# Lending 2048 columns of constants to one more expert unit

### Which function is being tuned?

```python
def first_block(x, ...):
    h = concatenate([meta, x])                       # 272 x 1024
    h = h + short_conv_mixer(rmsnorm(h), ...)        # layer 0
    h = h + hier_moe(rmsnorm(h), ...)                # expert stage 0
    shared = shared_kv_side(h, ...)                  # layer 1
    h = h + mla_mixer(rmsnorm(h), ..., *shared)
    h = h + hier_moe(rmsnorm(h), ...)                # expert stage 1
    return rmsnorm(h)[N_META:]

def hier_moe(xf, w_grp, w_exp, w_gate, w_up, w_down):    # 64 experts, two chosen for each token
    ...
    hh = silu(xb @ w_gate[e]) * (xb @ w_up[e])       # 1024 -> 256, for the tokens of expert e
    y += weight * (hh @ w_down[e])                   # 256 -> 1024
```

### What does the change do?

The constants from `reset` on (`reset`, `lev`, `cosm`, `sinm`, `rotm` and most of `cosn`) lie in 2048 neighbouring columns. These columns become the second place of unit 6, so `TWICE` is 6. In stage 0 the constants in those columns are not loaded at the start; in stage 1 they are overwritten once MLA's rotation is over. After each stage a transfer of 1 MB puts the constants there (`give_back`), and their readers wait for it. Three additions on VectorE that change the mask in `lev` move from the first expert stage to the second block's first layer.

```diff
-TWICE = 7
+TWICE = 6
...
+        borrowed = CONST_AT["reset"][0]
...
+            if odd and u == TWICE:
+                return consts[:, borrowed:borrowed + UNIT]
             if odd and u >= TWICE:
-                return x2_flat[:, 0:UNIT] if u == 10 else second_slots[:, 3 if u == 11 else u - TWICE, :]
+                return x2_flat[:, 0:UNIT] if u == 10 else second_slots[:, 3 if u == 11 else u - TWICE - 1, :]
...
+            def load_borrowed(layer):
+
+                sp.wait_ge(moe_sem[layer][f"landed{TWICE}"], 16)
+                sp.dma_start(expert_slot(TWICE, True), experts[layer, 1, TWICE]).then_inc(moe_sem[layer][f"landed{TWICE}"], 16)
+
+            def give_back(use):
+
+                sp.wait_ge(*use)
+                sp.dma_start(expert_slot(TWICE, True), consts_in[:, borrowed:borrowed + UNIT]).then_inc(const_in, 16)
...
                 sp.wait_ge(pr_done, 8 * layer + 8)
-                for u in range(TWICE, QU):
+                for u in range(TWICE + 1, QU):
...
-            sp.dma_start(consts[:, first_c:], consts_in[:, first_c:CONST_N]).then_inc(late_in, 16)
+            for at, end in ((first_c, borrowed), (borrowed + UNIT, CONST_N)):
+                sp.dma_start(consts[:, at:end], consts_in[:, at:end]).then_inc(late_in, 16)
...
+            load_borrowed(0)
             load_dense(*[(pr_done, 2 * u + 2) for u in range(4)])
-            load_experts(0)
+            back = load_experts(0)
             load_dense(*[(ml["a_done"], u + 1) for u in range(3)])
+            give_back(back)
             experts_first(1, range(RING, QU))
             load_dense(*[(ml["pj_done"], n) for n in (8, 14, 18, 23, 26)])
-            load_dense(*[(pr_done, 8 + 2 * u + 2) for u in range(4)])
-            load_experts(1)
+            load_dense((pr_done, 10))
+            sp.wait_ge(ml["q_ready"], 2)
+            load_borrowed(1)
+            load_dense(*[(pr_done, 8 + 2 * u + 2) for u in range(1, 4)])
+            back = load_experts(1)
...
+                    if layer == 0 and (what, n) == FIRST[PAIRS_OF_SLOTS - 1]:
+                        give_back(back)
...
                 t.next(ml["a_copied"])
+                t.next(const_in, 16)
                 mm(psum[:, 6, 0:T], C("rotm"), ml_kr, 0, 1).then_inc(ml["krot_done"], 1)
...
-                if layer == 0:
-                    lev = C("lev").rearrange("p (j t) -> p j t", j=7)
-                    for x in (lev[:, 4, :], lev[:, 5, :], C("ident")):
-                        tt(lev[:, MASK_OF[NEAR], :], lev[:, MASK_OF[NEAR], :], x, ALU.add)
...
                     bounds()
+                    t.next(const_in, 16)
+                    lev = C("lev").rearrange("p (j t) -> p j t", j=7)
+                    for x in (lev[:, 4, :], lev[:, 5, :], C("ident")):
+                        tt(lev[:, MASK_OF[NEAR], :], lev[:, MASK_OF[NEAR], :], x, ALU.add)
```

More of the change, by code:

```diff
@@ L290, in build @@
         second_slots = arena[:, 0:4 * UNIT].rearrange("p (s n) -> p s n", n=UNIT)
+        borrowed = CONST_AT["reset"][0]
+        assert borrowed + UNIT <= CONST_AT["sinn"][0]
         def expert_slot(u, odd=False):
+            if odd and u == TWICE:
+                return consts[:, borrowed:borrowed + UNIT]
             if odd and u >= TWICE:
-                return x2_flat[:, 0:UNIT] if u == 10 else second_slots[:, 3 if u == 11 else u - TWICE, :]
+                return x2_flat[:, 0:UNIT] if u == 10 else second_slots[:, 3 if u == 11 else u - TWICE - 1, :]
             if u < RING:
@@ L469, in load_experts @@
                         free_more[u - RING] = use
+                return m["used"], last * (2 * QU) + (3 * QU + TWICE + 1)
             load_dense(*[(cv_pe, 2 * u + 2) for u in range(PAIRS_OF_SLOTS)])
-            sp.dma_start(consts[:, first_c:], consts_in[:, first_c:CONST_N]).then_inc(late_in, 16)
+            for at, end in ((first_c, borrowed), (borrowed + UNIT, CONST_N)):
+                sp.dma_start(consts[:, at:end], consts_in[:, at:end]).then_inc(late_in, 16)
             sp.dma_start(whole_small, consts_in[:, CONST_N:]).then_inc(late_in, 16)
@@ L598, in residual @@
                 if layer == 0:
-                    t.next(late_in, 48)
+                    t.next(late_in, 64)
                     t.next(small_set, 4)
```

### What does the profiler show before the change?

How to read it: one execution, slowest core, us unless ns; L and a number is a source line. 1 busy time by engine, 2 the same in 40 slices (tenths; PEclk the granted TensorE clock), 3 DMA queues, 4 the chain that set the end, 5 groups by cost and what they waited for, 6 DMA issues and landing times.

```text
span 1832.3 us, 30962 instructions
## 1 busy us (share of the span) xinstructions
PE 1665.3 (91%) x12314; PEld 1199.3 (65%) x12314; DVE 831.7 (45%) x1503; ACT 648.6 (35%) x1169; POOL 62.9 (3%) x58
## 2 busy tenths in 40 slices
PE   8999788887879999978887878899999999999997
PEld 8995333342425869534242424499998989999897
DVE  5652121221214754322121212279866656886663
ACT  4432111111112643211111101166557645655763
POOL 1100000000001000000000000000001110000110
PEclk9999898888889999998888989999999999999999
DMA  8769999999999414999999999935542343554232
GB/s 311 241 263 414 422 422 421 421 422 422 421 421 418 163 64 158 415 422 422 421 421 421 422 421 421 409 116 169 177 162 93 99 155 126 173 170 155 93 116 92
DMA packets 89228, 526.48 MB, mean 287 GB/s; under 512 B 10032, under 2 KB 10288, under 8 KB 39728
## 3 DMA queue, kind: packets, MB, share of 16 engines
q1 hardware_dynamic: 89136, 525.19, 72.9%
HBM read 524.10 MB, written 1.05 MB: 287 GB/s over the span
## 4 chain that ended last, share of the span: by engine, by line
PE 59%; DMA 24%; SPq 8%; DVE 7%; ACT 2%; issue 1%; DVEq 0%
DMA arena<-experts 15%; PE banks L504 13%; PE banks L508 11%; PE banks L510 10%; PE banks L509 10%; DMA ring<-experts 9%; SPq L443 7%; PE banks L704 5%; PE banks L685 3%; PE banks L723 3%; DVE arena L1617 1%; DVE hT L1742 1%; DMA ring<-dense 1%; PE banks L565 1%; ACT arena L1456 1%
## 5 line engine op out<-in xcount | busy, mean ns | idle before, releaser
L508 PE MATMUL banks<-arena_parts,ring_parts 128*128 128x256 f32 (+1 forms) x1444 | 417.3, 289 | 7.3 <-ACT arena L1162 3.1
L510 PE MATMUL banks<-arena_parts,ring_parts 128*128 128x256 f32 (+1 forms) x1444 | 409.0, 283 | 0.0
L509 PE MATMUL banks<-arena_parts,ring_parts 128*128 128x256 f32 (+1 forms) x1444 | 408.4, 283 | 0.0
L504 PEld LDWEIGHTS banks<-arena 128*128 128x128 f32 (+1 forms) x2416 | 292.0, 191 | 56.1 <-issue 43.5
L704 PE MATMUL banks<-ring,arena 128*32 128x512 f32 x1536 | 232.5, 709 | 105.8 <-DMA ring<-experts 105.5
L504 PE MATMUL banks<-arena 128*128 128x128 f32 (+3 forms) x2416 | 325.2, 289 | 1.9 <-ACT arena L1162 1.4
L1162 ACT ACTIVATE arena<-banks 128x256 f32<-128x256 f32 (+9 forms) x366 | 156.7, 454 | 391.3 <-PE banks L716 153.3
L1597 DVE TENSOR_TENSOR ring_parts<-ring,ring_parts 128x1024 fp32r<-128x1024 f32 x204 | 245.2, 1236 | 100.1 <-ACT ring_parts L1162 88.3
L508 PEld LDWEIGHTS banks<-arena_parts,ring_parts 128*128 128x128 f32 x1444 | 272.5, 189 | 15.6 <-issue 7.9
L1162 ACT ACTIVATE ring_parts<-ring 128x1024 fp32r<-128x1024 f32 x208 | 215.8, 1057 | 176.5 <-DMA ring<-dense 176.0
L509 PEld LDWEIGHTS banks<-arena_parts,ring_parts 128*128 128x128 f32 x1444 | 272.8, 189 | 0.3
(11 more groups left out here) (223 smaller groups left out, 1570.3 us busy)
## 6 DMA issues: line engine op xcount, KB each, us to landing
ring<-experts SPq DMA_DIRECT2D x192, 1024.0 KB, 26.5
arena<-experts SPq DMA_DIRECT2D x160, 1024.0 KB, 22.1
ring<-dense SPq DMA_DIRECT2D x224, 512.0 KB, 4.8
at<-experts SPq DMA_DIRECT2D x16, 1024.0 KB, 24.0
x<-experts SPq DMA_DIRECT2D x16, 1024.0 KB, 22.5
consts<-consts_in SPq DMA_DIRECT2D x1, 1414.0 KB, 12.5
vecs<-vecs_in SPq DMA_DIRECT2D x1, 1125.5 KB, 14.5
hT<-h_in SPq DMA_DIRECT2D x2, 544.0 KB, 4.7
```

Of the source, the lines that this page charges most:

```text
L504: return pe.matmul(o, lhsT, rhs, start=(k == 0), stop=(k == n - 1))
L508: pe.matmul(o, lhsT[0], rhs[0], start=(k == 0), stop=False)
L509: pe.matmul(o, lhsT[0], rhs[1], start=False, stop=False)
L510: return pe.matmul(o, lhsT[1], rhs[0], start=False, stop=(k == n - 1))
```

### How fast was the old version?

| what | value |
|---|---|
| time, median of 3 runs (lowest to highest) | 1835.77 us (1835.57 to 1837.12) |
| the profiled execution: its time, its span | 1834.1 us, 1832.3 us |
| busy of the span: PE, PEld, DVE, ACT | 91%, 65%, 45%, 35% |
| read from HBM over the span | 524.10 MB, 287 GB/s |
| chain that ended last: PE, DMA, SPq | 59%, 24%, 8% |

### What was predicted before the run?

The prediction took transfers to bind both expert stages: 2.5 us saved in each, less one unit's matmuls, gives 1.5 us in stage 1 and 0.7 to 1.5 in stage 0, 2.2 to 3.0 in all; 1833.1 us, range 1830.5 to 1836.0.

### Faster or slower?

New time over old: 0.9968, so close to no change.

The changed kernel takes 1829.82 us (median of 11 runs, 1828.01 to 1832.59) against 1835.79 us for the kernel before in the same session (11 runs, 1833.25 to 1839.12). The ratio is 0.9968 with a 95% interval of 0.9960 to 0.9975: faster by 0.32%, some 6.0 us (4.6 to 7.3). The forecast was 1833.1 us, 2.7 us faster, and its range ended at 1830.5.

A forecast was written before the change was run, and what follows sets the result against it.

The forecast's parts named there:

- What sets the time: In both expert stages transfers bind at 419 GB/s; moving one 1 MB unit ahead ends each stage's stream 2.5 us earlier.
- The last wait: Two quads before a stage's end, TensorE's last wait for a transfer moves from unit 6 to unit 5, 2.5 us sooner.
- The hidden transfer: Ahead of the stages, the extra unit makes no dense unit late; returned constants travel in gaps, three VectorE additions are small.
- the whole 5 us: Both stages' full transfer saving could come through if the last wait moved elsewhere; the forecast otherwise had 2.2 to 3.0 us.
- the term behind the last wait: Three units multiplied instead of two after the wait: 0.96 us lost in stage 1, up to 1.82 us in stage 0.
- The strongest way to a slower end: Ahead of the stages, dense units come some 2.5 us late, stream gains nothing: about 1840 us; chance of slower 0.08.

### Why the gain was larger than forecast

**What sets the time.** The prediction said that the transfers bind in both expert stages, that one unit of 1 MB costs about 2.5 us of the stream, and that the change moves one unit of each stage into idle time ahead of it. This is the cause of the gain: unit 6 lies in its second place before the stage begins, and one transfer fewer stands in the full stream. With unit 6 lent in stage 0 alone the kernel is 0.17% faster, in stage 1 alone 0.14%, in both 0.32%; with all of the change but the lent place it keeps the time of before (ratio 0.9997, 0.9988 to 1.0006). Four traces of each stage without the place and three with it show what happens at the end of a stage (two of the kernels have idle matmuls put into MLA, outside the stages). Times are in us behind the stage's first gather, the 48 matmuls that collect the first tokens. The last wait is TensorE's last for a unit from HBM, and the gather behind it is the one for the stage's last quad:

| stage, unit 6 | last wait ends | from there to the next gather | whole stage, mean |
|---|---|---|---|
| 0, not lent | 416.3, 416.9, 417.6, 416.6 | 3.6, 3.4, 3.4, 3.6 | 455.5 |
| 0, lent | 413.8, 414.1, 413.8 | 4.4, 4.2, 2.7 | 452.8 |
| 1, not lent | 416.7, 416.5, 416.9, 416.5 | 1.9, 3.5, 1.9, 2.5 | 454.3 |
| 1, lent | 414.0, 414.1, 414.1 | 2.7, 3.2, 3.4 | 452.3 |

A whole stage is counted from its first gather to the first matmul of the norm behind it. Stage 0 is 2.7 us shorter and stage 1 2.0 us, 4.6 us in all, as the unrounded means add up; the interval of the timed gain begins there.

**The hidden transfer.** The prediction said that no dense unit (weights of the projections ahead of the stages) would come late by the extra megabyte, that the returned constants travel in gaps and that the moved additions are off the path. This held as far as it can be measured. With the late constants and the moved additions but no lent place the time did not move. Where the lent unit of stage 0 is transferred, at 75 us, the DMA share rose from 0.42 to 0.96, and TensorE was busy without a break from 60 to 120 us in both kernels. The lent unit of stage 1 was issued at 647 us, where the DMA share had been 0.01, and from 660 to 730 us TensorE had no break in either kernel.

**The last wait.** The prediction said that the last wait stands two quads (of four experts and 12 units each) before a stage's end, and that it would move from unit 6 to unit 5 and end 2.5 us sooner. It moved to unit 5 in all lent stages, and it ends 2.8 us sooner on the mean (416.8 against 414.0). The forecast let the whole 5 us through only if the wait moved elsewhere; it did not, and still more came through than the sum had.

**The step that failed: the term behind the last wait.** Behind the last wait three units are multiplied instead of two. For the extra one the prediction took off 0.96 us in stage 1 and 0.96 to 1.8 us in stage 0, from two rows of one execution. Measured over the traces, the stretch grew by 0.3 us in stage 0 and by 0.7 us in stage 1, from 3.0 to 3.4 us on the mean: 0.5 us per stage. From the spread of the values this mean is known to some 0.4 us, an estimate, so that a price near nothing is not excluded, and 0.96 us not firmly either; the 1.8 us is. A unit has no fixed price there: with one place less in the kernel before, a single unit stood behind the wait and took 1.5 and 1.9 us, so that the second unit costs about 1.3 us and the third 0.5.

The clock in that stretch is not the same in each execution. TensorE waits there about 1.4 us ahead of each unit, which it multiplies in 1.1 us, and then the granted clock drops from 2.4 to 1.2 GHz for several microseconds. Where it is low (0.50 of full speed), two units take 3.4 to 3.6 us, where it is high 1.9 us. Stage 1 of the kernel before was of the quick kind in its first trace (1.9 us); of the four stages 1 without the lent place, two were not (2.5 and 3.5 us). And a third unit can fall behind the low stretch. In stage 0 of the changed kernel, one microsecond to a row:

```profile
550.00:551.00 1.00, 1.00 (x9) 0.20 (x5) 0.00 (x0) 0.00 (x0) 0.00 (x0) 0.50 1.02 426
551.00:552.00 1.00, 1.00 (x12) 0.18 (x4) 0.00 (x0) 0.00 (x0) 0.00 (x0) 0.94 1.00 418
```

The clock rose just behind 551 us, and units 6 and 7 took 2.8 us together, where in the kernel before they took 3.6 us at the lower clock. That the third unit is cheap because it tends to fall there fits these rows; no run sets the clock in that stretch, so it is not shown. The Trainium skill (TensorE: Matmul & The Clock Gate, Part 1) says that the gate knows two levels, follows the recent activity of TensorE, and is not restarted with a kernel, so that a change of clock falls elsewhere in each run; the traces agree, with the same two units at 1.9 to 3.6 us.

So 2.8 - 0.5 = 2.3 us come through per stage, where the forecast had 1.1 to 1.5. Of the surplus 0.3 us is the transfer (2.8 us instead of 2.5), and the rest is the term behind the wait.

**What the forecast did not hold.** The two stages give 4.6 us of 6.0. In MLA, the attention between the stages, the change takes no work away. Yet the four kernels that do not lend in stage 0 had TensorE at 1.2 GHz for 3.4 us behind two short gaps, and the two that lend there had not; the stretch from the norm to stage 1 took 149.9 and 148.2 us on the mean. With the stages this would be 6.3 us. But six executions can fall so by chance, and nothing in the change was found that would cause it. Idle matmuls put into those gaps removed the low stretch and cost about as much themselves or more (1836.29 and 1831.43 us for the kernel before and the changed one), so that they settle nothing. In that pair neither trace has the low stretch, and the same part still took 151.2 and 150.0 us, mostly because one wait of TensorE for ScalarE took 1.84 us in the one and 0.82 us in the other: a microsecond can differ there without the clock. The pair lies 4.9 us apart, near the 4.6 us of the two stages, but each of its times is known only to 1.7 us. The remaining 1.4 us lie inside the spread of the measurement, and their origin is open.

**The other side.** The strongest way to a slower end was that dense units come late while the stream gains nothing. It did not appear in any run.

### What carries over to other kernels?

Where a stage is bound by a saturated stream of transfers, as here at 419 GB/s, SBUF that is idle during the stage can hold one more unit fetched ahead of it, if the stream has room there. The stage should then end earlier by that transfer less what must be computed behind the last unit to land (here 2.8 less 0.5 us). Find the last wait first, and ask which unit will be the last after the change. Where TensorE is starved, read the price of its work behind a wait from several executions: one trace gave 1.9 us for work that took up to 3.5 us in others, a difference almost as large as the gain of a stage.

### What did the hardware show that was not expected?

The same 16 matmuls behind the last wait of stage 1, in kernels that are alike there, took 1.9, 3.5, 1.9 and 2.5 us: in the quickest the granted clock was 1.00 of full speed, in the slowest 0.50. An idle matmul of 512 columns in f32 runs as two matmuls and takes 0.91 us at 2.4 GHz, so the three that were put into a gap filled 2.73 us.
